# Where the three key transposes stand in a round of paged attention

### Which function is being tuned?

```python
def stick_breaking(q, k, v, bias, q_pos, k_pos):
    z = jnp.einsum('bqhd,bkhd->bhqk', q, k, preferred_element_type=jnp.float32) * (SB_HEAD_DIM ** -0.5)
    z = z + bias.astype(jnp.float32)[None, :, None, None]
    mask = k_pos[None, :] < q_pos[:, None]
    log_keep = jnp.where(mask, jax.nn.log_sigmoid(-z), 0.0)
    log_after = lax.cumsum(log_keep, axis=3, reverse=True) - log_keep
    a = jnp.where(mask, jnp.exp(jax.nn.log_sigmoid(z) + log_after), 0.0)
    return jnp.einsum('bhqk,bkhd->bqhd', a.astype(v.dtype), v)
```

### What was edited?

On TensorE the key jobs of the next round, which stood one behind the other ahead of `turn_weights`, are spread: job 0 stands ahead of `use`, job 1 behind `use` and ahead of the second score chunk, job 2 where all three stood. ScalarE's list is changed to match: it copies jobs 0 and 1 ahead of the sigmoids of the second chunk, job 2 behind them. The number of instructions, the ring's order and the buffers are as before.

```diff
@@ pe_att, the rounds
                 for u in T_AT.get(G - 1, []):
                     for c in range(len(spans(BU[u][1]))):
                         prompt_use(u, c)
+                if G + 1 < NG_S:
+                    key_turn(G + 1, 0)
                 if G >= 2:
                     use(G - 2)
+                if G + 1 < NG_S:
+                    key_turn(G + 1, 1)
                 for u, c in zs[1:]:
                     prompt_scores(u, c)
                 if G + 1 < NG_S:
-                    for c in range(3):
-                        key_turn(G + 1, c)
+                    key_turn(G + 1, 2)
                 if G:
                     turn_weights(G - 1)
@@ act_att, the rounds
                 breaks(G)
                 for half in half_at_step(G):
                     prompt_out(half)
+                if G + 1 < NG_S:
+                    for c in range(2):
+                        keys(G + 1, c)
                 for u, c in zs[1:]:
                     prompt_breaks(u, c)
+                if G + 1 < NG_S:
+                    keys(G + 1, 2)
                 if G == 0:
                     act_mem_hi(act, 1)
-                if G + 1 < NG_S:
-                    for c in range(3):
-                        keys(G + 1, c)
                 if G:
                     weights(G - 1)
```

### Where does the old version spend its time?

One profiled execution on the slowest core, in us unless ns is written; L12 is line 12 of the kernel. 1 busy time (PEld: TensorE's weight loads), 2 busy tenths in 40 slices (PEclk: granted clock), 3 DMA queues, 4 the chain that ended last, 5 costly groups with the idle time before them and its releaser, 6 DMA issues.

```text
span 2797.4 us, 58520 instructions
## 1 busy us (share of the span) xinstructions
PE 2671.3 (95%) x23168; PEld 2421.9 (87%) x23168; DVE 1813.0 (65%) x2988; ACT 1342.4 (48%) x2520; POOL 142.0 (5%) x248
## 2 busy tenths in 40 slices
PE   7999998999999999899998999998989999999998
PEld 6998898999999878799997666666989999998777
DVE  4334328888888778633105777775259888887786
ACT  5363216555454434624225777775065554554343
POOL 0000000000000120000111000000000000000210
PEclk9999999999999999999999999999999999999999
DMA  4122212222222886322457777767122222226874
GB/s 151 59 69 70 80 51 73 84 70 77 80 72 76 295 280 202 111 87 90 135 151 237 248 248 242 242 222 253 48 80 70 84 69 77 83 70 200 286 246 139
DMA packets 244835, 385.06 MB, mean 138 GB/s; under 512 B 16200, under 2 KB 144734, under 8 KB 244652
## 3 DMA queue, kind: packets, MB, share of 16 engines
q1 hardware_dynamic: 209776, 283.10, 31.6%
q0 software_dynamic: 25536, 90.69, 9.3%
q10 hardware_dynamic: 9340, 8.66, 1.0%
HBM read 309.74 MB, written 72.64 MB: 137 GB/s over the span
## 4 chain that ended last, share of the span: by engine, by line
PE 76%; DVE 7%; DMA 6%; issue 5%; ACT 5%; SPq 0%; POOL 0%; ACTq 0%; DVEq 0%; POOLq 0%
PE ps L416 19%; PE ps L417 19%; PE ps L418 19%; PE ps L1394 2%; PE ps L1314 2%; PE ps L1386 2%; PE ps L1326 2%; PE ps L1412 2%; PE ps L1358 2%; DMA wd_s<-d_two 1%; DMA d_two<-wd_s 1%; PE ps L425 1%; PE ps L426 1%; DMA d_two<-in_w_down_dram 1%; PE ps L542 1%
## 5 line engine op out<-in xcount | busy, mean ns | idle before, releaser
L416 PE MATMUL ps<-w_hi,act_hi 128*128 128x256 f32 x1600 | 460.2, 288 | 6.1 <-ACT v_all L769 1.7
L418 PE MATMUL ps<-w_hi,act_lo 128*128 128x256 f32 x1600 | 453.3, 283 | 0.0
L417 PE MATMUL ps<-w_lo,act_hi 128*128 128x256 f32 x1600 | 453.2, 283 | 0.0
L416 PE MATMUL ps<-t_hi,wa_hi 128*128 128x272 f32 x1408 | 405.9, 288 | 2.1 <-DVE up_u L2119 1.3
L417 PE MATMUL ps<-t_lo,wa_hi 128*128 128x272 f32 x1408 | 405.6, 288 | 0.0
L418 PE MATMUL ps<-t_hi,wa_lo 128*128 128x272 f32 x1408 | 404.3, 287 | 0.0
L416 PEld LDWEIGHTS ps<-w_hi,act_hi 128*128 128x128 f32 x1600 | 304.6, 190 | 16.5 <-issue 9.7
L416 PE MATMUL ps<-b_hi,wa_hi 128*128 128x272 f32 x1056 | 306.8, 291 | 11.5 <-ACT b_sum L1965 7.5
L417 PE MATMUL ps<-b_lo,wa_hi 128*128 128x272 f32 x1056 | 306.3, 290 | 0.0
L417 PEld LDWEIGHTS ps<-w_lo,act_hi 128*128 128x128 f32 x1600 | 305.7, 191 | 0.0
L418 PEld LDWEIGHTS ps<-w_hi,act_lo 128*128 128x128 f32 x1600 | 305.3, 191 | 0.0
(11 more groups left out here) (365 smaller groups left out, 5372.8 us busy)
## 6 DMA issues: line engine op xcount, KB each, us to landing
pk_raw<-in_cache_sb_k_dram SPq DMA_DIRECT2D x128, 384.0 KB, 3.7
w_raw<-in_w_up_dram SPq DMA_DIRECT2D x88, 512.0 KB, 4.8
d_raw<-in_w_down_dram SPq DMA_DIRECT2D x154, 256.0 KB, 3.4
gated<-g_out POOLq DMA_DIRECT2D x44, 544.0 KB, 3.0
gt<-gated SPq DMA_DIRECT2D x44, 288.0 KB, 4.7
pv_hi<-in_cache_sb_v_dram SPq DMA_DIRECT2D x32, 384.0 KB, 4.1
pv_lo<-in_cache_sb_v_dram SPq DMA_DIRECT2D x32, 384.0 KB, 4.1
pv_raw<-in_cache_sb_v_dram SPq DMA_DIRECT2D x32, 384.0 KB, 4.7
```

The costliest lines, as they stand in the source:

```text
L416: pe.matmul(out, ahi, bhi, start=first, stop=False, **kw)
L417: pe.matmul(out, ahi, blo, start=False, stop=False, **kw)
L418: return pe.matmul(out, alo, bhi, start=False, stop=last, **kw)
```

### How fast was the old version?

| what | value |
|---|---|
| time, median of 3 runs | 2794.13 us (2787.39 to 2796.33) |
| the profiled execution: its time, its span | 2799.0 us, 2797.4 us |
| TensorE (PE) busy in the span | 2671.3 us, 95% |
| VectorE (DVE) busy | 1813.0 us, 65% |
| ScalarE (ACT) busy | 1342.4 us, 48% |
| mean granted TensorE clock, as a share of full speed | 0.987 |
| TensorE's share of the chain that ended last | 76% |

### What was predicted before the run?

TensorE, busy 95.43 of 100 us, was taken to bound the attention rounds. Minus 5.6, minus 3 and plus 5 us were summed to about minus 3.5 us: 2791 us, with eight chances in ten for 2783 to 2799.

### Did it help?

The edit hardly moved the run time (+0.43%).

The kernel became slower: 2806.01 us (median of 7 runs, 2802.77 to 2811.23) against 2794.13 us (median of 7, 2787.39 to 2797.94); the ratio is 1.0043, 95% interval 1.0029 to 1.0057. The granted TensorE clock is 0.987 in both profiled executions, and the number of instructions is the same, so 12 us went into waiting and into the order of the work.

The account below looks back on a forecast made before the run.

Parts of the forecast that it names:

- TensorE's 5.6 us ahead of the weights' transpose vanish: In the twelve two-chunk rounds, TensorE's wait for ScalarE's key copies ahead of the weights' transpose should vanish: minus 5.6 us.
- Minus 3 us ahead of the prompt's transposes: Of 7.4 us waited ahead of the prompt's transposes in some 52 rounds, about 0.06 us a round should go: minus 3 us.
- Plus 5 us for added changes of operand: On TensorE, some 72 added changes of operand shape should cost 0.05 to 0.1 us each: plus 5 us.
- The strongest way to the other side: Each added switch exposes a 0.2 us weight load: plus 14 against minus 6, 2803 us; slower by over 0.3% got 0.13.

### Why was the prediction wrong?

**The main cause.** The prediction was 2791 us, about 3.5 us less than before. The change made the kernel slower by 12 us instead, to 2806.01 us, in two ways of nearly the same size. In the twelve rounds with two score chunks it put two key jobs ahead of the second chunk, which delayed the chunk by 1.17 us, and with it its sigmoids, the last copy of keys behind them and VectorE's products; with the new order in those rounds alone the attention rounds took 6.7 us more. In the other rounds it parted the run of key transposes, at 0.10 us a round (0.22 us in eleven), without ending the wait that it was aimed at; with the new order in those alone they took 6.5 us more. With the split kept everywhere and the second chunk put ahead of the key jobs the kernel took as long as before (ratio 1.0001). That is a balance: the twelve rounds were 5.8 us shorter than before, and all the others together still 6.8 us longer. So the delay of that chunk stands behind one half of the loss, and the parting behind the other.

**"TensorE's 5.6 us ahead of the weights' transpose vanish": they did, and came back behind it.** That wait, 0.47 us in each of the twelve rounds, is 0.0 us after. But the third key job's copy still stood behind the second chunk's sigmoids, and the prompt's transposes need its bank: in six of the rounds TensorE waits 0.95 us there now. In the other six, which have no prompt transposes, the next score chunk waits for the delayed sigmoids instead, 3.4 us in all. The prediction counted minus 5.6 us; with the new order in the twelve rounds alone these rounds took 2.5 us more. The prediction looked at the job that waited, not at the next one in the ring of three banks. With the second chunk ahead of the key jobs, and its sigmoids ahead of all copies, the two-chunk rounds were 0.48 us shorter each than in the kernel before, so the gain was to be had, by another order.

**What the prediction left out: who waits for the second chunk.** The prediction counted TensorE's gaps and put a wait for VectorE, busy 74%, at nothing. VectorE has room, on average; but for the widest units of prompt work (1024 columns) its work on one head takes 0.69 + 2.29 + 1.23 = 4.2 us, two heads in a row, and TensorE transposes their result in the very next round. The chunk began 1.17 us later in the round, VectorE's last product ended 1.17 us later, and TensorE stood some 0.6 us for it in the middle of a run of transposes: 4.1 us in all, by the list of waits. The six rounds in which this falls, those between the two of a pair of two-chunk rounds, took 5.2 us more, the largest loss of any kind of round, and only 0.6 us more once the chunk came first.

**"Minus 3 us ahead of the prompt's transposes": nothing came.** These transposes wait for the copy of key job 1, and that job still stood directly ahead of job 2 and the weights' transpose in a one-chunk round. The prediction saw this and put the gain at 0.06 us a round. But counted from the key transposes directly ahead, the end of the copy and the weights' transpose both came 0.5 us sooner, so nothing was left: the gap between the weights' transpose and the prompt's was 0.49 us before and 0.50 after. Where all three key jobs stood together ahead of the sample group's products, so that the copies ran behind these, the gap fell to 0.22 us and the kernel to 2782.17 us (ratio 0.9965).

**"Plus 5 us for added changes of operand": right in kind, too small in size.** The prediction had 0.05 to 0.1 us for a change of operand shape, one in each round and two in the twelve. Four key transposes that stand alone between two products hold TensorE for 0.59 us, 0.13 more than four in a row; a plain one-chunk round became 0.10 us longer. In the eleven rounds without prompt products it is 0.22 us: before, two of the sample products (128x8 operands) ran beside the scores (128x32 operands), and with the key transposes between them they no longer do; scores and products took 1.66 us before and 1.00 + 0.79 = 1.79 us after. In the one-chunk rounds that makes 35 x 0.10 + 11 x 0.22 = 5.9 us, where 46 changes at the 0.07 us of the prediction's total are 3.2; what the changes cost in the twelve is not separated. The page "TensorEngine Tiling (Array Packing)" of the Trainium skill says, under Key Properties, that changing the tiling mode, and not merely the tile, drains TensorE, and that different tiles can work in parallel. The rows fit that, at 0.10 to 0.22 us for one more pair of changes, but they show operand shapes and no modes.

**The strongest way to the other side** was named as exposed weight loads of 0.2 us at each of 72 changes. The total of that guess, 2803 us, lay near the result by luck: half of the loss is the delayed chunk. Whether the cost of the changes, 0.10 to 0.22 us a round, is an exposed weight load or something else, no run separates.

One thing stays open. Timed, the two halves of the change cost 9.5 us each by their ratios (1.0034, interval 6 to 13 us), 19 us together, where the whole change cost 12 (8 to 16); the rounds in their traces show 6.5 and 6.7. The intervals hold these, so that the halves add up is shown by the rounds and not by the times, and which half is larger is not known.

### What carries over to other kernels?

Before a job is moved forward in an engine's list, look at what it is moved ahead of, and follow that job to its last user: an engine that is 26% idle can still be late for one unit, since its chain of 4 us steps begins when its input does. In a ring of buffers a wait that is taken away from one job can go to the next whose buffer is copied late; here it ended where the copies ran behind other work of TensorE. Where the copies of transposes are to be hidden, try to move the whole run of them first: with the run of key transposes whole and ahead of the sample group's products in the one-chunk rounds the kernel took 2782.17 us, with the run parted in the same rounds 2801.67.

### What did the runs show of the hardware?

That small products overlap with others was not expected: in the rounds without prompt products two of the sample products (128x8 operands) start 0.47 us into the scores, whose twelve matmuls (128x32 operands) take 1.06 us, and ahead of the last three of these, which stand before them in TensorE's list. By the kernel the scores go to three of the four groups of 32 partitions and the products to all four; that the two are those of the fourth group is likely but not shown. A run of four full-size transposes between the two kinds costs 0.22 us where it costs 0.10 us elsewhere. One such round on TensorE in the kernel before, and then the same round after the change:

```profile
1713.82 0.85 PE L1326 MATMUL ps<-k_t,qb 128*32 128x256 f32 x9
...
1714.29 0.28 PE L1358 MATMUL ps<-pv_hi,a_t 128*8 128x64 f32 x2
1714.49 0.39 PE L1326 MATMUL ps<-k_t,qb 128*32 128x256 f32 x3
1714.70 0.85 PE L1358 MATMUL ps<-pv_hi,a_t 128*8 128x64 f32 x46
...
1715.48 1.53 PE L1314 MATMUL ps<-ident,pk_raw 128*128 128x128 f32 x12
```

```profile
1720.08 1.06 PE L1326 MATMUL ps<-k_t,qb 128*32 128x256 f32 x12
...
1721.08 0.66 PE L1314 MATMUL ps<-ident,pk_raw 128*128 128x128 f32 x4
...
1721.66 0.86 PE L1358 MATMUL ps<-pv_hi,a_t 128*8 128x64 f32 x48
...
1722.45 1.09 PE L1314 MATMUL ps<-ident,pk_raw 128*128 128x128 f32 x8
```

The rounds repeat closely: of the plain one-chunk rounds most differ by 0.01 us within a trace and between traces, so that 0.1 us in a round can be read from single profiles, while the time of the whole kernel, with runs some 10 us apart, needs intervals.
